# One tap of seven long-convolution blocks moved from VectorE to ScalarE and GpSimd

## Chip, cores and metric

One Trainium2 chip, all 8 cores, each with one sequence of the prompt group and sixteen of the sample group; no core waits for another. The metric is the device time of the slowest core in microseconds. Columns below are elements per partition.

## What is computed

Two layers of a decoder trunk. Each has a SwiGLU FFN, two token mixers side by side from one input projection (a Mamba-2 branch with a state scan, and a short gated convolution), a gated merge, and a second FFN. The change touches the long causal convolution ahead of the scan, over the 2048 channels of x, B and C:

```python
def causal_dwconv(u, buf, w):      # u (B,L,C), buf (B,3,C), w (4,C)
    ext = jnp.concatenate([buf, u], axis=1)
    y = ext[:, 0:L] * w[0]
    for k in range(1, 4):
        y = y + ext[:, k:k + L] * w[k]
    return y, ext[:, L:]

xbc_c, new_buf_xbc = causal_dwconv(xbc, buf_xbc, ssd_conv_w)
xbc_c = jax.nn.silu(xbc_c + ssd_conv_b)
```

## The kernel before

Everything is kept transposed: channels on the 128 partitions, tokens along the columns. A core has five tiles of tokens, four of the prompt with 512 columns (k = 0 to 3) and the sample tile with 128 (`SMP`). The projection is cut into blocks m of 128 channels; the long convolution has 16 of them per tile.

The order of the work is a list of slots, built by `Plan`. Each engine's program (`pe_program`, `act_program`, `dve_program`, `pool_program`, `sp_program`) walks the same list and issues its own part of each slot, with waits on semaphores; each engine works strictly in its own order.

**The x/z stage** is the first part of `Plan.tile` (L220), once per layer and tile: a slot `dt`, then eight times "x block 2b, x block 2b+1, z block b", then `be`. Tile 0 takes the sample tile along, so every one of its slots comes twice, sample first. A slot is a group of eight matmuls (`mixed`, L850) into one PSUM bank: with tiles 1 to 3 the banks go round from 0 to 5; with tile 0 a prompt x block has bank m % 4, a prompt z block bank 4, and every sample x and z group bank 5. A bank is waited for in `bank` (L814) until what read it last has passed: for a prompt x group the last tap (`tap`), for a sample x group ScalarE's `sx`, for a z group its Silu (`zs`). Small matmuls of the cumulative sums (`cum`, at x block 5) and of the sample sequences' decay (`cdb`, at x block 7) stand between tile 0's groups.

What the stage does behind a prompt x group:

- ScalarE (`conv_in`, L1114): `acc[m % 4]` = PSUM x w3, then the last three columns to `hist_x`, which signals `hist`. The four `acc` buffers are halves of `yg` and `E`, and the profile shows them by these names. Behind the group of an odd m from 3 on it also makes the Silus of blocks m-3 and m-2 (`conv_silu`, L1144) into `P` or `Q` (`xc`); those of 14 and 15 come at `be`. Then comes the z slot's Silu (`z_gate`, L1153): `QS` or `PS` for the sample tile, `P` or `Q` for the prompt.
- VectorE (`taps`, L1480) works in pairs, in the slot of the odd block: tap 2 of both blocks (511 columns), tap 1 of both (510), tap 0 of both (509), each `acc += PSUM shifted x w`; the first waits for `hist`. In tiles 1 to 3 an add of three columns (`hc`) per block follows, `carry`. Block m's Silu waits for `tap` in tile 0 and for `carry` elsewhere.
- For a sample x group: ScalarE copies state and block to `p_c` and scales into `ySacc` (`sx`), VectorE adds three taps of 128 columns, GpSimd copies the new state from `p_c` to `csx` (ScalarE waits for that copy two blocks later).
- GpSimd has nothing else in the stages of tiles 1 to 3. In tile 0's stage of layer 0 it also issues the loads of four odd w_in blocks straight into a weight slot (`fly`, from F32 to BF16 on the way), each in the slot after the one that last used the weight slot (`weights` in `pool_program`, L1786), waiting for TensorE's last group of it. There are NSLOT = 5 weight slots `ws`. The other weights of the stage are loaded through SyncE from `wscr`.
- The background steps `da` and `cum2` of VectorE (decay sums, `t_de`) stand in z slots; ScalarE's `cum_out` (L1168), two copies to `p_sg`, waits for `cum2`.

`n_tmp` is two buffers of 512 columns, used by the norms and, as `p_u`, by the short convolution in the stage after. After `be` come the short convolution, the chunks of the scan and the gated outputs (slots `sc` to `wo`).

Of the kernel before, what the change touches and what calls it, by code (L numbers as in the profile page):

```python
# [8 lines left out]
AF = mybir.ActivationFunctionType  # L9
ALU = mybir.AluOpType  # L10
# [18 lines left out]
SMP = 4  # L29
# [14 lines left out]
def X_CW(l, k): return 5 * l + k  # L44
def X_CB(l): return 5 * l + 4
# [458 lines left out]
def build_program(table=None):  # L504
# [52 lines left out]
    def pb(b, n=512, off=0):  # L557
        return psum[:, b * 512 + off:b * 512 + off + n]
# [29 lines left out]
    xbcv = alloc("xbcv", [128, 16, NX], F32)  # L588
# [13 lines left out]
    n_tmp = [alloc(f"n_tmp{i}", [128, 512], F32) for i in range(2)]  # L602
# [40 lines left out]
    acc = [yg[:, 0:4, :], yg[:, 4:8, :], E_t[0][:, 0:4, :], E_t[0][:, 4:8, :]]  # L643
    acc = [a.rearrange("p a b -> p (a b)") for a in acc]
# [62 lines left out]
    def seq3(ap):  # L707
        return ap.rearrange("p (b t) -> p b t", t=LS)
# [4 lines left out]
    def xc(l, m):  # L713
        q = REG[1 - l]
        return q[0][:, m, :] if m < 8 else q[1][:, m - 8, :]
# [36 lines left out]
    def times_rstd_by(nid):  # L752

        l, i, k = nid
        return "app" if (i == 1 and k in (1, 2, 3)) or (i == 2 and k == 2) else "apd"

    def x_key(q):
        return "s" if q == SMP else "p"

# [10 lines left out]
    AT = {(s["kind"], s["l"], s["k"], s["m"]): s["i"] for s in S if s["kind"] in MIXED}  # L770
# [284 lines left out]
    def act_program(e):  # L1055
        ac = Eng(e, sig, True)
# [57 lines left out]
        def conv_in(s):  # L1114
            l, k, m, b, i = s["l"], s["k"], s["m"], s["bank"], s["i"]
            w3 = xbcv[:, m, X_CW(l, 3):X_CW(l, 3) + 1]
            if k == SMP:
                X = EXT[l]
                pv = p_c[m % 2][:, 0:NS * 11].rearrange("p (b t) -> p b t", t=11)
                if m >= 4:  # L1120
                    ac.wait_ge("xss", (l, SMP, m - 4))
                if m >= 2:
                    ac.wait_ge("csx", (l, m - 2))
                    ac.wait_ge("tapS", AT["x", l, SMP, m - 2])
                else:
                    ac.wait_ge("csxl", l)
                ac.wait_ge("px", i)
                ac.acopy(pv[:, :, 0:3], X["csx"][:, m, :, :])
                ac.acopy(pv[:, :, 3:11], seq3(pb(b, 128)))
                ac.act(ySacc[:, m % 4, :], pb(b, 128), AF.Identity, "sx", i, scale=w3)  # L1130
                return
            if m >= 4:
                ac.wait_ge("xsp", (l, k, m - 4))
            elif k > 0:
                ac.wait_ge("yn", ((l, k - 1, 3), 1))
            elif l == 1:
                ac.wait_ge("csp", 0)
            if k > 0 and m == 0:
                ac.wait_ge("hc", (l, k))
            ac.wait_ge("px", i)  # L1140
            ac.act(acc[m % 4], pb(b), AF.Identity, scale=w3)
            ac.acopy(hist_x[:, m, :], pb(b, 3, 509), "hist", i)

        def conv_silu(l, k, m):  # L1144
            cb = xbcv[:, m, X_CB(l):X_CB(l) + 1]
            if k == SMP:
                ac.wait_ge("tapS", AT["x", l, k, m])
                ac.act(EXT[l]["xbcs"][:, m, :], ySacc[:, m % 4, :], AF.Silu, "xss", (l, k, m), bias=cb)
            else:
                ac.wait_ge("carry" if k > 0 else "tap", AT["x", l, k, m])  # L1150
                ac.act(xc(l, m), acc[m % 4], AF.Silu, "xsp", (l, k, m), bias=cb)

        def z_gate(s):  # L1153
# [127 lines left out]
        for s in S:  # L1281
            kind = s["kind"]
# [14 lines left out]
            elif kind == "be":  # L1297
                l, k = s["l"], s["k"]
# [16 lines left out]
            for it in s["bg"]:  # L1315
# [29 lines left out]
                elif step == "f0":  # L1345
                    l = it[1]
# [7 lines left out]
                elif step == "fg":  # L1354
                    k, kc = it[1:]
                    ac.wait_ge("res", (1, 2, k, kc))
                    ac.wait_ge("sqr", ((2, 0, k), kc))
                    x = x_at("g", 1, k)
# [3 lines left out]
    def dve_program(e):  # L1362
# [117 lines left out]
        def taps(s):  # L1480

            l, k, m = s["l"], s["k"], s["m"]
            if m % 2 == 0:
                return
            two = [(q, S[AT["x", l, k, q]]) for q in (m - 1, m)]
            w = lambda q, kk: xbcv[:, q, X_CW(l, kk):X_CW(l, kk) + 1]
            if k == SMP:
                for kk in range(3):
                    for q, t in two:
                        A = seq3(ySacc[:, q % 4, :])  # L1490
                        pv = p_c[q % 2][:, 0:NS * 11].rearrange("p (b t) -> p b t", t=11)
                        if kk == 0:
                            ve.wait_ge("sx", t["i"])
                        else:
                            ve.wait_ge("ts%d" % (kk - 1), t["i"])
                        ve.stt(A, pv[:, :, kk:kk + LS], w(q, kk), A, ALU.mult, ALU.add, ("ts0", "ts1", "tapS")[kk], t["i"])
                return
            for kk in (2, 1, 0):
                d = 3 - kk
                for q, t in two:  # L1500
                    A = acc[q % 4]
                    if kk == 2:
                        ve.wait_ge("hist", t["i"])
                    else:
                        ve.wait_ge("tp%d" % (kk + 1), t["i"])
                    ve.stt(A[:, d:512], pb(t["bank"], 512 - d), w(q, kk), A[:, d:512], ALU.mult, ALU.add, ("tap", "tp1", "tp2")[kk], t["i"])
            if k > 0:
                for q, t in two:
                    ve.wait_ge("hc", (l, k))
                    ve.wait_ge("tap", t["i"])  # L1510
                    ve.tt(acc[q % 4][:, 0:3], acc[q % 4][:, 0:3], hc[:, q, :], ALU.add, "carry", t["i"])
# [134 lines left out]
        for s in S:  # L1646
            kind = s["kind"]
# [31 lines left out]
            elif kind == "sh":  # L1679
                l, k, m = s["l"], s["k"], s["m"]  # L1680
# [6 lines left out]
            elif kind == "sb":  # L1687
                l, k, m = s["l"], s["k"], s["m"]
# [11 lines left out]
            for it in s["bg"]:  # L1700
# [7 lines left out]
                elif step == "fa":  # L1708
                    k, kc = it[1:]
                    ve.wait_ge("rs", (2, 0, k))  # L1710
                    x = x_at("g", 1, k)[:, kc, :]
                    ve.stt(x, x, vecsT[:, kc, V_NFIN:V_NFIN + 1], norm_bufs((2, 0, k))[1][:], ALU.mult, ALU.mult, "fa", (k, kc))
                elif step == "fl":
                    k, kc = it[1:]
# [9 lines left out]
                elif step == "cda":  # L1724
                    l = it[1]
# [12 lines left out]
                elif step == "n":  # L1738
                    c = it[1]
                    l, k, ci = c  # L1740
                    ve.wait_ge("ga", c)
                    normed(yg, lambda m: sz(l)[:, m, 128 * ci:128 * ci + 128], l, "yn", lambda h: (c, h))
                elif step == "f0":
                    l = it[1]
# [3 lines left out]
                elif step == "f2":  # L1748
                    l = it[1]
                    ve.wait_ge("gaS", l)  # L1750
                    normed(ySacc, lambda m: szs(l)[:, m, :], l, "ynS", lambda h: l if h else (l, 0))
                elif step == "qc":
                    l, b = it[1:]
# [32 lines left out]
    def pool_program(e):  # L1786
        po = Eng(e, sig, True)
# [78 lines left out]
        for s in S:  # L1866
            kind, i = s["kind"], s["i"]
            if kind == "x" and s["k"] == SMP:
                l, m = s["l"], s["m"]
                pv = p_c[m % 2][:, 0:NS * 11].rearrange("p (b t) -> p b t", t=11)  # L1870
                po.wait_ge("sx", i)
                po.copy(EXT[l]["csx"][:, m, :, :], pv[:, :, 8:11], "csx", (l, m))
            elif kind == "od":
                l, k, m = s["l"], s["k"], s["m"]
                mv = (EXT[l]["m1s"] if k == SMP else EXT[l]["m1"])[:, m, :]
                po.wait_ge("od", i)
                po.tt(mv, mv, p_c[MERGE[i]][:, 0:NT[k]], ALU.add, "mm", (l, k, m))
            for it in s["bg"]:
                step = it[0]
                if step == "sq" and it[3] == "pool" and it[2]:  # L1880
                    add_square(po, it[1], it[2])
                elif step == "ap" and times_rstd_by(it[1]) == "app" and it[1][2] != SMP:
                    times_factor(po, *it[1:])
                elif step == "cast":
                    l, b = it[1:]
                    po.dma(wscr[l, b], mix_src(l, b), "cv%d" % cast_group(b), (l, b))
                elif step == "set2":
                    po.dma(ident_b[:], ident_in, "ident", 0)
                    po.dma(wdt[:], w_dt.rearrange("l p n -> p l n"), "wdt", 0)
                elif step == "ldt":  # L1890
                    seq_t(*it[1:])
                elif step == "x":
                    seg(it[1], 0)
                elif step == "e0":
                    seg(it[1], 1)
                elif step == "c0":
                    chunk_c(it[1], 0)
                elif step == "c1":
                    chunk_c(it[1], 1)
                elif step == "qa":  # L1900
                    l, b = it[1:]
                    if b + 1 < NS and any(b in r and b + 1 in r for r in SEQS):
                        seq_t(l, b + 1)
                elif step == "qc":
                    l, b = it[1:]
                    if b + 1 < NS and not any(b in r and b + 1 in r for r in SEQS):
                        seq_t(l, b + 1)
                elif step == "fl" and it[2] in (3, 6):
                    scale_last(po, *it[1:])
            for b in due.get(i, ()):  # L1910
                weights(b)
            for w, t in wdue.get(i, ()):
                down(i, w, t)
# [272 lines left out]
```

## Time and profile before

| what | value |
|---|---|
| median of 3 runs | 3742.59 us (3740.45 to 4243.89) |
| profiled execution | 3757.22 us, its span 3755.4 us on the slowest core (core 1) |
| spans of the 8 cores | 3713.7 to 3755.4 us |
| TensorE busy | 3537.4 us, 94% of the span |
| VectorE busy | 1723.0 us, 46% |
| ScalarE busy | 1495.2 us, 40% |
| GpSimd busy | 815.4 us, 22% |

Busy time is the sum of an engine's instructions; TensorE's matmuls overlap and their ends are modelled. In the profile's rows PE is TensorE, DVE is VectorE, ACT is ScalarE, POOL is GpSimd, SP is SyncE, and L12 is line 12 of the kernel. Most lines are helpers' (`stt` L477, `act` L486, `tt` L468, `mm` L489), so instructions are told apart by their tiles, `out<-in`. The chain of waits goes back from the last instruction, at each step to what released it.

### The profile page before, as it was taken

To read this page: it belongs to the slowest core of one execution; us is meant where nothing else is said; L and a number is where in the kernel's file an instruction comes from. 1 tells how busy PE (TensorE), PEld (TensorE's weight loads), DVE (VectorE), ACT (ScalarE), POOL (GpSimd) and SP (SyncE) were. 2 spreads that over 40 slices of the span, in tenths; PEclk is the share of its full clock that TensorE was granted. 3 is DMA by queue.
4 is the path that set the end of the run, shared out by engine and by line. 5 is a ranking of instruction groups with operands and counts; after the bars stand their busy time and mean duration, and the time that the engine had idled before them with its cause. 6 is when DMAs were issued, how large, how long until landed. Compare 5 with 4: busy or idle time off the path is not lost.

```text
span 3755.4 us, 59777 instructions; the slowest of 8 cores (3713.7 to 3755.4 us)
## 1 busy us (share of the span) xinstructions
PE 3537.4 (94%) x22207; PEld 1772.3 (47%) x22207; DVE 1723.0 (46%) x3530; ACT 1495.2 (40%) x2636; POOL 815.4 (22%) x996
## 2 busy tenths in 40 slices
PE   3999999889999998999999999998999999899998
PEld 1445445544444454554445544455444444455443
DVE  3222225757676754323323222286676766432333
ACT  3131214655656663312303212166475756332232
POOL 0010110351515250111101101024252525200000
PEclk9789999999999999999999999999999999999999
DMA  6679775677676545795847768443848564445263
GB/s 130 110 132 154 138 130 126 184 199 243 182 241 191 163 134 120 129 153 92 140 89 118 126 118 151 89 146 109 276 149 266 162 197 141 118 85 99 45 133 84
DMA packets 139493, 543.83 MB, mean 145 GB/s; under 512 B 17712, under 2 KB 19408, under 8 KB 137168
## 3 DMA queue, kind: packets, MB, share of 16 engines
q0 software_dynamic: 54560, 230.81, 37.5%
q1 hardware_dynamic: 84656, 309.20, 24.8%
q8 instruction: 189, 3.10, 0.3%
q14 instruction: 88, 0.72, 0.1%
HBM read 717.43 MB, written 91.05 MB: 215 GB/s over the span
## 4 chain that ended last, share of the span: by engine, by line
PE 75%; DVE 9%; ACT 7%; DMA 5%; issue 4%; POOL 1%; DVEq 0%; SPq 0%; POOLq 0%; ACTq 0%
PE psum L489 74%; DMA ws<-w_ada 2%; DMA ws<-ffn_w_gu 1%; DVE n_tmp L477 1%; ACT L486 1%; ACT E L486 1%; ACT Rb L486 1%; ACT n_tmp L486 1%; DVE E L477 1%; DMA wdq<-ffn_w_down 1%; DVE xdt L468 1%; ACT psum L486 1%; DVE vT L468 1%; ACT P L486 1%; DVE x L477 0%
## 5 line engine op out<-in xcount | busy, mean ns | idle before, releaser
L489 PE MATMUL psum<-P,ws 128*128 128x512 bf16 x5120 | 1184.1, 389 | 49.8 <-ACT P L486 10.9
L489 PE MATMUL psum<-Q,ws 128*128 128x512 bf16 x5120 | 1147.2, 381 | 32.2 <-DVE vT L468 11.0
L489 PEld LDWEIGHTS psum<-P,ws 128*128 128x128 bf16 x5120 | 499.7, 100 | 650.6 <-issue 159.1
L489 PEld LDWEIGHTS psum<-Q,ws 128*128 128x128 bf16 x5120 | 493.7, 98 | 608.0 <-issue 54.0
L468 DVE TENSOR_TENSOR hid<-f_sg,psum 128x512 bf16<-128x512 f32 (+1 forms) x440 | 267.2, 607 | 938.9 <-PE psum L489 892.6
L489 PE MATMUL psum<-hid,wdq 128*128 128x512 bf16 (+1 forms) x3520 | 650.1, 347 | 0.8 <-DMA wdq<-ffn_w_down 0.8
L486 ACT ACTIVATE f_sg<-psum 128x512 f32<-128x512 f32 (+1 forms) x440 | 233.6, 531 | 848.9 <-PE psum L489 848.4
L489 PEld LDWEIGHTS psum<-hid,wdq 128*128 128x128 bf16 x3520 | 314.6, 98 | 331.8 <-issue 1.2
L477 DVE SCALAR_TENSOR_TENSOR x<-psum,modT,x 128x512 f32<-128x512 f32 x192 | 144.0, 750 | 489.4 <-PE psum L489 489.4
L486 ACT ACTIVATE n_tmp<-x 128x512 f32<-128x512 f32 x216 | 133.6, 624 | 227.8 <-DVE x L477 175.2
L468 POOL TENSOR_TENSOR E<-t_ac,Rb 128x512 f32<-128x512 f32 x136 | 140.5, 1058 | 366.0 <-DVE t_de L468 344.6
L486 ACT ACT_TABLE_LOAD x128 | 164.2, 1283 | 135.8 <-DVE xS L468 75.5
L501 POOL DMA_DIRECT2D ws<-ffn_w_gu x176 | 93.8, 537 | 572.7 <-PE psum L489 567.9
L501 POOL DMA_DIRECT2D ws<-w_ada x72 | 39.6, 552 | 713.3 <-PE psum L489 700.8
L486 ACT ACTIVATE Q<-n_tmp,modT 128x512 bf16<-128x512 f32 x96 | 77.3, 812 | 203.4 <-DVE n_tmp L468 168.4
L501 POOL DMA_DIRECT2D wdq<-ffn_w_down x64 | 34.2, 534 | 565.8 <-PE psum L489 549.0
L486 ACT ACTIVATE P<-n_tmp,modT 128x512 bf16<-128x512 f32 x96 | 76.4, 811 | 200.4 <-DVE n_tmp L468 158.8
L477 DVE SCALAR_TENSOR_TENSOR yg<-psum,xbcv,yg 128x511 f32<-128x511 f32 (+2 forms) x192 | 130.7, 740 | 36.3 <-ACT hist_x L483 36.3
L486 ACT ACTIVATE E<-E 128x1024 f32<-128x1024 f32 x136 | 143.4, 1054 | 2.2
L477 DVE SCALAR_TENSOR_TENSOR E<-psum,xbcv,E 128x511 f32<-128x511 f32 (+2 forms) x192 | 130.9, 740 | 25.6 <-ACT hist_x L483 25.6
L489 PE MATMUL psum<-m,ws 128*128 128x512 bf16 x512 | 122.1, 390 | 10.1 <-POOL m L468 4.5
L486 ACT ACTIVATE p_sg<-psum 128x512 f32<-128x512 f32 (+1 forms) x160 | 81.5, 526 | 103.6 <-PE psum L489 103.1
(211 smaller groups left out, 3489.6 us busy)
## 6 DMA issues: line engine op xcount, KB each, us to landing
ws<-wscr SPq DMA_DIRECT2D x336, 512.0 KB, 4.6
ws<-ffn_w_gu POOLq DMA_DIRECT2D x176, 512.0 KB, 9.4
wdq<-ffn_w_down POOLq DMA_DIRECT2D x64, 704.0 KB, 7.8
ws<-w_ada POOLq DMA_DIRECT2D x72, 512.0 KB, 7.3
Rb<-ascr SPq DMA_DIRECT2D x64, 512.0 KB, 5.1
wscr<-w_in POOLq DMA_DIRECT2D x50, 512.0 KB, 13.0
xscr<-x SPq DMA_DIRECT2D x32, 512.0 KB, 7.5
x<-xscr SPq DMA_DIRECT2D x32, 512.0 KB, 9.2
```

What stands on the lines that cost most here:

```text
L468: self.put(self.e.tensor_tensor(out=out, in0=a, in1=b, op=op), name, key)
L477: self.put(self.e.scalar_tensor_tensor(out=out, in0=a, scalar=s, in1=b, op0=op0, op1=op1), name, key)
L486: self.put(self.e.activation(out=out, in_=a, func=func, **kw), name, key)
L489: self.put(self.e.matmul(out, lhsT=lhsT, rhs=rhs, start=start, stop=stop), name, key)
L501: self.put(self.e.dma_start(out=out, in_=a), name, key, 16)
```

## The change

For the prompt tiles, blocks m = 1, 3, 5, 7, 9, 11 and 13 are `lent`. For these, ScalarE makes tap 2's product into `n_tmp[m // 2 % 2]`, between the first product and `hist_x`; VectorE leaves tap 2 out and waits for `hist` at tap 1; GpSimd adds the product into `acc` once VectorE's last step on the block (`tap` in tile 0, `carry` elsewhere) is done, and signals `lent`; the block's Silu waits for that. In GpSimd's order the add stands in the block's own slot, ahead of that slot's background steps and of the weight loads issued behind it.

```diff
--- before.py
+++ after.py
@@ -754,6 +754,10 @@
         l, i, k = nid
         return "app" if (i == 1 and k in (1, 2, 3)) or (i == 2 and k == 2) else "apd"
 
+    def lent(q, m):
+
+        return q != SMP and m % 2 == 1 and m < 15
+
     def x_key(q):
         return "s" if q == SMP else "p"
 
@@ -1139,6 +1143,8 @@
                 ac.wait_ge("hc", (l, k))
             ac.wait_ge("px", i)
             ac.act(acc[m % 4], pb(b), AF.Identity, scale=w3)
+            if lent(k, m):
+                ac.act(n_tmp[m // 2 % 2][:, 0:511], pb(b, 511), AF.Identity, scale=xbcv[:, m, X_CW(l, 2):X_CW(l, 2) + 1])
             ac.acopy(hist_x[:, m, :], pb(b, 3, 509), "hist", i)
 
         def conv_silu(l, k, m):
@@ -1147,7 +1153,7 @@
                 ac.wait_ge("tapS", AT["x", l, k, m])
                 ac.act(EXT[l]["xbcs"][:, m, :], ySacc[:, m % 4, :], AF.Silu, "xss", (l, k, m), bias=cb)
             else:
-                ac.wait_ge("carry" if k > 0 else "tap", AT["x", l, k, m])
+                ac.wait_ge("lent" if lent(k, m) else ("carry" if k > 0 else "tap"), AT["x", l, k, m])
                 ac.act(xc(l, m), acc[m % 4], AF.Silu, "xsp", (l, k, m), bias=cb)
 
         def z_gate(s):
@@ -1499,7 +1505,9 @@
                 d = 3 - kk
                 for q, t in two:
                     A = acc[q % 4]
-                    if kk == 2:
+                    if lent(k, q) and kk == 2:
+                        continue
+                    if kk == (1 if lent(k, q) else 2):
                         ve.wait_ge("hist", t["i"])
                     else:
                         ve.wait_ge("tp%d" % (kk + 1), t["i"])
@@ -1870,6 +1878,10 @@
                 pv = p_c[m % 2][:, 0:NS * 11].rearrange("p (b t) -> p b t", t=11)
                 po.wait_ge("sx", i)
                 po.copy(EXT[l]["csx"][:, m, :, :], pv[:, :, 8:11], "csx", (l, m))
+            elif kind == "x" and lent(s["k"], s["m"]):
+                l, k, m = s["l"], s["k"], s["m"]
+                po.wait_ge("carry" if k > 0 else "tap", i)
+                po.tt(acc[m % 4][:, 1:512], acc[m % 4][:, 1:512], n_tmp[m // 2 % 2][:, 0:511], ALU.add, "lent", i)
             elif kind == "od":
                 l, k, m = s["l"], s["k"], s["m"]
                 mv = (EXT[l]["m1s"] if k == SMP else EXT[l]["m1"])[:, m, :]
```

## Rows read from the trace of the kernel before

**Rows 1.** the chain that ended last, its shares by engine (page, part 4).

```profile
PE 75%; DVE 9%; ACT 7%; DMA 5%; issue 4%; POOL 1%; DVEq 0%; SPq 0%; POOLq 0%; ACTq 0%
```

**Rows 2.** windows, tile 0's and tile 1's x/z stage, layer 0 (columns as named in the first line).

```profile
core 1: us, PE busy (x) PEld busy (x) DVE busy (x) ACT busy (x) POOL busy (x), PEclk, DMA share, GB/s
613.00:676.00 63.00, 61.27 (x439) 35.05 (x440) 47.14 (x101) 45.61 (x132) 7.42 (x23) 0.97 0.74 185
856.00:906.00 50.00, 48.61 (x267) 23.07 (x267) 35.71 (x75) 31.38 (x65) 0.00 (x0) 1.00 0.93 291
```

**Rows 3.** chain of waits, tile 0's x/z stage, layer 0 (start us, us, what).

```profile
617.77 0.69 ACT yg L486
...
627.06 10.95 PE psum L489 x82
638.11 10.57 PE psum L489 x80
648.70 0.69 ACT yg L486
649.44 1.23 ACT Q L486 x2
650.98 4.52 PE psum L489 x32
655.52 0.69 ACT E L486
```

**Rows 4.** timeline of ScalarE, tile 0, layer 0 (start, us, engine, line, what, idle before).

```profile
636.68 0.73 ACT L483 COPY p_sg<-psum 16x128 f32<-16x128 f32 x2 [0.20 <-DVE t_de L468]
...
655.52 0.69 ACT L486 ACTIVATE E<-psum,xbcv 128x512 f32<-128x512 f32 x1 [0.29 <-PE psum L489]
656.11 0.15 ACT L483 COPY hist_x<-psum 128x3 f32<-128x3 f32 x1
656.15 1.34 ACT L486 ACTIVATE Q<-yg,xbcv 128x512 bf16<-128x512 f32 x2
657.39 0.27 ACT L486 ACTIVATE QS<-psum 128x128 bf16<-128x128 f32 x1
```

**Rows 5.** timeline of TensorE, tile 0, layer 0.

```profile
653.60 1.89 PE L489 MATMUL psum<-P,ws 128*128 128x512 bf16 x8
655.32 0.61 PE L489 MATMUL psum<-PS,ws 128*128 128x128 bf16 x8
655.77 1.89 PE L489 MATMUL psum<-P,ws 128*128 128x512 bf16 x8
657.80 0.61 PE L489 MATMUL psum<-PS,ws 128*128 128x128 bf16 x8
```

**Rows 6.** chain of waits, tile 0's x/z stage, layer 1.

```profile
2474.09 0.69 ACT yg L486
```

**Rows 7.** chain of waits, x/z stages of tiles 1 and 2, layer 0.

```profile
879.40 19.17 PE psum L489 x88
...
1035.90 52.45 PE psum L489 x316
```

**Rows 8.** timeline of ScalarE, tile 1, layer 0.

```profile
893.41 0.69 ACT L486 ACTIVATE yg<-psum,xbcv 128x512 f32<-128x512 f32 x1 [0.99 <-PE psum L489]
```

**Rows 9.** timeline of VectorE, tile 1, layer 0.

```profile
894.18 3.37 DVE L477 SCALAR_TENSOR_TENSOR yg<-psum,xbcv,yg 128x511 f32<-128x511 f32 x5 [0.95 <-ACT hist_x L483]
```

**Rows 10.** groups of GpSimd by form (busy us, mean ns, idle before).

```profile
L468 POOL TENSOR_TENSOR n_acc<-n_acc,n_tmp 128x512 f32<-128x512 f32 x40 | 50.7, 1268 | 78.0 <-ACT n_tmp L486 77.5
...
L468 POOL TENSOR_TENSOR x<-x,f_acc 128x512 f32<-128x512 f32 x2 | 3.4, 1732 | 34.6 <-ACT f_acc L486 34.6
```

**Rows 11.** groups of VectorE by form.

```profile
L468 DVE TENSOR_TENSOR n_acc<-n_acc,n_tmp 128x512 f32<-128x512 f32 x95 | 65.4, 688 | 22.6 <-ACT n_tmp L486 22.1 <-DVE n_acc L468 0.2
...
L468 DVE TENSOR_TENSOR x<-x,f_acc 128x512 f32<-128x512 f32 x6 | 5.8, 1037 | 2.2 <-ACT f_acc L486 2.2
```

**Rows 12.** timeline of GpSimd, tile 0, layer 0.

```profile
649.22 0.53 POOL L501 DMA_DIRECT2D ws<-w_in  x1 [1.09 <-PE psum L489]
```

**Rows 13.** DMA issues by line, 600 to 780 us (KB each, median us to landing).

```profile
ws<-w_in POOLq DMA_DIRECT2D x12, 512.0 KB, 6.7
```

## The prediction

> **What bounds the kernel now.** I read the chain of waits first: TensorE holds 75% of the span, VectorE 9%, ScalarE 7% [rows 1]. A VectorE instruction removed is therefore worth nothing by itself; what counts is what the chain of the stage touched runs through. That stage is the x/z stage: all x groups of a tile with the z groups between them, one per layer and tile, eight in all. The stretches of tile 0 and tile 1 [rows 2] show two kinds. In tile 1 (50 us) ScalarE is busy 31 us and VectorE 36 us. In tile 0, which takes the sample tile along (63 us), ScalarE is busy 45.6 us and VectorE 47.1 us; neither is full, so only the order of the waits can tell.
>
> For tile 0 I took the chain through the stage [rows 3]. The reader is to see a loop of 6.82 us from one odd prompt block to the next (648.70 to 655.52): TensorE 4.52 us, then ScalarE's first product of the odd block, its carry of three columns (a gap of 0.05 us in this view), two Silus (`Q` x2, 1.23 us), and TensorE again. ScalarE's own timeline [rows 4] says why: behind block 11 it issues product (655.52), `hist_x` (656.11), two Silus (656.15) and then the sample tile's Silu of z (`QS`, 657.39). The next sample x group shares PSUM bank 5 with that z group, so TensorE may start it only when `QS` is through: 657.39 + 0.27 = 657.66, and it starts at 657.80. TensorE's own work is done earlier [rows 5]: a group of eight 512-column matmuls takes 1.72 us from its start to the start of the next (653.60 to 655.32; the 1.89 us of its record has a modelled tail), so the z group begun at 655.77 is through at 657.49, and TensorE stands idle for 0.31 us. The 0.14 us from the end of `QS` to 657.80 is the signal's way. So in this loop ScalarE, not VectorE, ends last. VectorE is nowhere in it.
>
> In tiles 1 to 3 the chain is TensorE alone: 88 matmuls for 19.17 us, in another tile 316 in a row for 52.45 us [rows 7]. ScalarE waits 0.99 us for TensorE before an odd block's product [rows 8], and VectorE waits 0.95 us for `hist_x` in each pair of blocks [rows 9].
>
> **The change, part by part.** It touches 7 blocks x 4 tiles x 2 layers = 56 blocks.
>
> *Removed from VectorE:* one tap of 511 columns per block. Five taps in a row take 3.37 us [rows 9], 0.67 us each: 56 x 0.67 = 38 us of VectorE time. None is on the chain, so I value it at nothing, with one exception. In tile 0 ScalarE waits 0.20 us for VectorE's `t_de` behind block 5's taps (636.68) [rows 4], and TensorE's next sample group follows that. VectorE comes there earlier; the gain is at most those 0.20 us, once a layer: -0.4 us. At the end of each stage, where the chain does pass through VectorE's taps, the last pair (14, 15) isn't changed.
>
> *Added to ScalarE:* one product of 511 columns from PSUM with a scale per partition, the form of the one ahead of `hist_x`. That one is 0.69 us alone, and the next instruction starts 0.59 us behind it (655.52 to 656.11) [rows 4]: 0.59 us each, 56 x 0.59 = 33 us in all. It stands ahead of `hist_x`, so the odd block's taps, the two Silus and the z Silu behind it all move by 0.59 us.
> - Tiles 1 to 3 (42 of them): ScalarE's 0.99 us waits [rows 8] cover it, and on VectorE three taps are left after `hist_x` instead of five (the two of the even block go ahead of it), so it ends 0.59 - 2 x 0.67 = 0.75 us earlier. Cost 0. Without that cover it would be 42 x 0.59 = 25 us.
> - Tile 0 (14 of them): the Silu of z is the last to arrive. Where the loop shows, at blocks 1 (617.77), 3, 9 (648.70), 11 (655.52) and 13, TensorE is already waiting, so all 0.59 us counts. At blocks 5 and 7 the chain stays on TensorE for 10.95 and 10.57 us [rows 3], since the cumulative sums and the decay of the sample sequences put extra small matmuls between the z group and the odd block; this is over 1 us of room, and I value them at nothing. Layer 1 has the same loop at 2474.09 [rows 6]. So 5 x 0.59 x 2 = 5.9 us.
>
> *Added to GpSimd:* an add with two SBUF inputs of 511 columns. The nearest row is `n_acc<-n_acc,n_tmp` at 1.27 us [rows 10]. The Silu of a lent block now waits for it, and it runs one odd slot later. The taps end some 2.1 us after the odd block's `hist_x`, the add some 3.5 us after, and the Silu is wanted about 5.2 us (the pair's period, three groups of 1.72) plus 0.67 us for the Silu ahead of it after: over 2 us of room in tiles 1 to 3, more in tile 0. Cost 0; if the add took twice its row, still 0.
>
> *Queued behind the new GpSimd wait:* in tiles 1 to 3 nothing but the scan's `seg`, which waits for the stage's end anyway. In tile 0 the copies of the sample tile's state, which ScalarE wants two blocks later, and in layer 0 the loads of w_in straight into the weight slots. The one of 649.22 [rows 12] now stands behind block 9's add and goes out near 654.1. Such a load lands after 6.7 us [rows 13]: 660.8. Its slot is first wanted by block 14's sample group, one period of 6.82 us behind the group of 657.80 [rows 5]: 664.6, by then moved back by some 2 us. Room 4 us or more: cost 0. The DMAs are the same ones in the same order.
>
> *Contention.* At the end of the kernel VectorE and GpSimd share the `x<-x,f_acc` operation, two SBUF inputs each: 1037 ns on VectorE and 1732 ns on GpSimd, where a two-input add otherwise takes 688 and 1268 ns [rows 10, 11]. The taps read one input from PSUM and one from SBUF. Undisturbed, GpSimd's adds cost nothing; stretched like those rows, each add would add some 0.35 us to one VectorE tap, which the 0.95 us wait swallows. The Trainium skill ("GPSIMD Engine Reference", section Specifications) says that GpSimd shares its SBUF interfaces with VectorE and that contention comes with two-port modes or two SBUF inputs; by it only the sample tile's taps of tile 0 would be stretched, by the other reading all of them.
>
> **The sum.** -0.4 + 5.9 = +5.5 us. The profiled execution took 3757.2 us (span 3755.4), so 3762.7 us; against the median of 3742.6 the profiled one is 0.4% long, and the same 5.5 us on the median give 3748.1 us. A delay in tile 0 isn't taken back later: each following load is issued when TensorE frees a slot, so it moves with it.
>
> **Rivals.**
> - *It costs nothing.* If the 0.3 us in which TensorE idles were set by something else, or a later transfer bound the path whatever TensorE does, the product would vanish: 3742.6. For it: the loop's margin is thin. Against: TensorE is ready at 657.49 and starts 0.14 us behind `QS`, and the loop repeats in both layers.
> - *VectorE was the bound after all (faster).* Bank release by the last tap would then set TensorE's pace, and every lent block would give 0.67 us: -38 us, 3705. Against: 0.95 us of wait in each pair, and the unbroken TensorE chain. A milder form, only the 0.2 us waits given back and the product hidden: 3742.
> - *ScalarE becomes the bound in all tiles (slower).* 56 x 0.59 = +33 us: 3776. For it: ScalarE is 63% busy in tile 1's stage. Against: 0.99 us before the odd product and as much before the even one. It decides only if ScalarE's load per pair passes the 5.2 us of the pair.
> - *The weight loads come late (slower).* GpSimd issues the four w_in loads of tile 0's stage, those behind a lent block, up to 5 us later. It decides where a load takes over 11 us instead of 6.7; one that takes 15 us stops TensorE for about 4 us, three of them for 12: 3760.
> - *Contention beyond the waits:* taps stretched by half in tile 0 as well, so that the last pair starts late: about 14 x 0.35 = +5 us more, 3753.
>
> **How the numbers follow.** Chances: forecast 0.62, nothing 0.18, VectorE bound 0.03, ScalarE bound everywhere 0.03, weight loads 0.07, contention 0.07. The nothing case and the noise of a single median reach down to 3736, the late loads up to 3762; that leaves out the two far cases. A measurement of this kernel tells about 2% (75 us) from no change; no case reaches that, so within 2% gets 0.98, with 0.01 for what I have not thought of on either side.
>
> **What would show it.** Right: in tile 0 the period from odd block to odd block goes from 6.82 to 7.41 us for blocks 3, 9, 11 and 13, with TensorE's chain of about 10.9 us round blocks 5 and 7 unchanged; tile 0's stage is 2.7 to 3 us longer in both layers, that of tiles 1 to 3 equal to 0.3 us; VectorE's busy time is 38 us lower, ScalarE's 33 to 38 us higher, GpSimd's 71 us higher (56 x 1.27). Wrong: tile 0's period unchanged, so ScalarE was not last; any stage of tiles 1 to 3 moved; a wait of TensorE for `ws<-w_in`; a Silu waiting for GpSimd's add.

## The result, and the profile after

The ratio of the changed kernel to the one before is 1.0043 [1.0023, 1.0062], about 16 us longer (9 to 23). The first four runs of the changed kernel had a median of 3818.16 us (3753.63 to 3921.06) beside 3744.65 for the kernel before. In some executions, of either kernel, the cores of a die (0 to 3 or 4 to 7) were granted a lower clock and took some per cent longer; the ratios leave those executions out, and the core means in the table below take only dies whose four cores were all granted 0.986 or more. The profiled execution took 3767.71 us (span 3765.8 on core 5), the one of before 3757.22.

The page's busy times of the kernel after:

```profile
PE 3540.5 (94%) x22207; PEld 1771.1 (47%) x22207; DVE 1711.9 (45%) x3474; ACT 1526.3 (41%) x2692; POOL 886.3 (24%) x1052
```

Before, VectorE had 1723.0, ScalarE 1495.2 and GpSimd 815.4. So GpSimd got 70.9 us and ScalarE 31.1, a little under the 33 to 38 forecast, but VectorE gave up only 11.1 where 38 was forecast. The shares of the chain that ended last hardly moved [rows 1]:

```profile
PE 75%; DVE 8%; ACT 7%; DMA 5%; issue 4%; POOL 1%; DVEq 0%; SPq 0%; ACTq 0%; POOLq 0%
```

The window of tile 0's x/z stage, layer 0 (it answers to the first of [rows 2]):

```profile
core 5: us, PE busy (x) PEld busy (x) DVE busy (x) ACT busy (x) POOL busy (x), PEclk, DMA share, GB/s
621.10:686.70 65.60, 61.68 (x446) 35.61 (x446) 49.67 (x95) 49.78 (x143) 16.50 (x31) 0.97 0.68 171
```

ScalarE's share of it went from 72% (45.61 of 63.00 us) to 76%, and VectorE's hardly changed (75% to 76%). Neither is full.

The chain of waits through tile 0's stage, to be read beside [rows 3] (start us, us, what):

```profile
635.39 21.36 PE psum L489 x162
656.77 0.69 ACT yg L486
657.46 0.58 ACT n_tmp L486
...
659.63 4.52 PE psum L489 x32
664.17 0.69 ACT E L486
```

Two things are to be seen. The loop is there as before, with the new product (`n_tmp`, 0.58 us) in it: 656.77 to 664.17 is 7.40 us, where it was 6.82. And round blocks 5 and 7 TensorE now runs for 21.36 us without a break, where the chain had two pieces, 10.95 and 10.57, with 0.1 us between them behind ScalarE's wait for VectorE's `t_de` [rows 4]. The chain of layer 1 has the same loop (it answers to [rows 6]; 2482.87 to 2490.27):

```profile
2482.87 0.69 ACT yg L486
...
2490.27 0.69 ACT E L486
```

ScalarE's timeline behind block 11 (it answers to [rows 4]), and TensorE's ([rows 5]); columns start, us, engine, line, what, idle before:

```profile
664.17 0.69 ACT L486 ACTIVATE E<-psum,xbcv 128x512 f32<-128x512 f32 x1 [0.29 <-PE psum L489]
664.76 0.68 ACT L486 ACTIVATE n_tmp<-psum,xbcv 128x511 f32<-128x511 f32 x1
665.33 0.16 ACT L483 COPY hist_x<-psum 128x3 f32<-128x3 f32 x1
665.37 1.35 ACT L486 ACTIVATE Q<-yg,xbcv 128x512 bf16<-128x512 f32 x2
666.60 0.28 ACT L486 ACTIVATE QS<-psum 128x128 bf16<-128x128 f32 x1
```

```profile
664.42 1.89 PE L489 MATMUL psum<-P,ws 128*128 128x512 bf16 x8
667.03 0.61 PE L489 MATMUL psum<-PS,ws 128*128 128x128 bf16 x8 [0.72 <-ACT QS L486]
```

`QS` starts 2.43 us behind the first product instead of 1.87. The sample x group starts 2.61 us behind the z group instead of 2.03, and what was 0.31 us of idle TensorE (2.03 less the 1.72 of a group), hidden in the record by the modelled tail, is now 0.89 us and shows as a wait of 0.72 for ScalarE's `QS`.

In tile 1 the cover held. ScalarE ([rows 8]) and VectorE ([rows 9]):

```profile
899.72 0.69 ACT L486 ACTIVATE yg<-psum,xbcv 128x512 f32<-128x512 f32 x1 [0.99 <-PE psum L489]
900.30 0.68 ACT L486 ACTIVATE n_tmp<-psum,xbcv 128x511 f32<-128x511 f32 x1
...
903.17 0.69 ACT L486 ACTIVATE E<-psum,xbcv 128x512 f32<-128x512 f32 x1 [0.42 <-PE psum L489]
```

```profile
898.76 1.53 DVE L477 SCALAR_TENSOR_TENSOR yg<-psum,xbcv,yg 128x511 f32<-128x511 f32 x2 [0.62 <-ACT hist_x L483]
901.06 2.06 DVE L477 SCALAR_TENSOR_TENSOR yg<-psum,xbcv,yg 128x510 f32<-128x510 f32 x3 [0.77 <-ACT hist_x L483]
```

ScalarE waits 0.99 us ahead of the odd product and, with the new one behind it, 0.42 ahead of the next even one: TensorE still sets the pace. The w_in loads land as before (6.9 us against 6.7, [rows 13]):

```profile
ws<-w_in POOLq DMA_DIRECT2D x12, 512.0 KB, 6.9
```

To set whole stages side by side I use the copies to `hist_x` on ScalarE, one per block. The first of a tile's stage is block 0's, the last block 15's. In layer 1 they stood at these times, before on core 1 and after on core 5 (tile 0's first and last, tile 1's last, tile 2's first):

```profile
2441.11 0.17 ACT L483 COPY hist_x<-psum 128x3 f32<-128x3 f32 x1
...
2495.15 0.15 ACT L483 COPY hist_x<-psum 128x3 f32<-128x3 f32 x1
...
2717.72 0.15 ACT L483 COPY hist_x<-psum 128x3 f32<-128x3 f32 x1
...
2861.17 0.15 ACT L483 COPY hist_x<-psum 128x3 f32<-128x3 f32 x1
```

```profile
2448.99 0.17 ACT L483 COPY hist_x<-psum 128x3 f32<-128x3 f32 x1
...
2505.66 0.15 ACT L483 COPY hist_x<-psum 128x3 f32<-128x3 f32 x1
...
2725.84 0.15 ACT L483 COPY hist_x<-psum 128x3 f32<-128x3 f32 x1
...
2869.28 0.15 ACT L483 COPY hist_x<-psum 128x3 f32<-128x3 f32 x1
```

Tile 0's stage is 56.67 us long instead of 54.04, and the stretch behind tile 1 143.44 instead of 143.45. The same reading of every kernel, in layer 1 on its least disturbed core, good to 0.03 us (in every profile, the one of before too, some cores are 1 to 2 us longer in tile 0). The last column is the mean span of the four cores of a die, less that of the kernel before in the same timing, with a 95% interval:

| kernel | tile 0, blocks 0 to 15 | loop at 3, 9, 11 | behind tile 1 | ratio to before, slowest core | core mean less before, us |
|---|---|---|---|---|---|
| before | 54.04 | 6.82 | 143.45 | | |
| after | 56.67 | 7.40 | 143.44 | 1.0043 [1.0023, 1.0062] | none |
| after_again | 56.67 | 7.40 | 143.44 | 1.0021 [1.0010, 1.0031] | 4.0 [1.7, 5.9] |
| tiles_1_to_3 | 54.04 | 6.82 | 143.45 | 1.0022 [0.9992, 1.0052] | -1.0 [-2.6, 0.6] |
| tile_0_only | 56.67 | 7.40 | 143.44 | 1.0013 [1.0002, 1.0023] | 6.3 [3.8, 8.4] |
| tap_dropped | 53.79 | 6.82 | 143.43 | 0.9995 [0.9984, 1.0007] | 0.4 [-1.5, 2.1] |
| product_alone | 57.10 | 7.40 | 143.44 | none | 4.6 [0.2, 8.9], two dies |
| product_twice | 59.55 | 7.98 | 143.44 | none | 10.6 [9.0, 12.0] |
| z_first_before | 52.83 | 6.52 | 143.44 | 0.9995 [0.9983, 1.0007] | -2.6 [-4.3, -1.1] |
| z_first_after | 53.15 | 6.52 | 143.44 | 0.9993 [0.9981, 1.0006] | -1.1 [-2.5, 0.1] |
| add_twice | 56.67 | 7.40 | 143.44 | none | 6.9, one die |
| tap_15_dropped | 54.04 | 6.82 | 142.13 | 0.9972 [0.9940, 1.0004] | -12.2 [-13.4, -10.9] |
| lend_14 | 54.18 | 6.82 | 142.39 | 0.9979 [0.9944, 1.0015] | -8.8 [-10.2, -7.5] |
| lend_14_z_first | 52.97 | 6.52 | 142.40 | 0.9989 [0.9961, 1.0017] | -9.8 [-11.7, -7.9] |

The stages of tiles 1 and 2 are 38.94 and 38.20 us in all of these. In layer 0 tile 0's stage went from 54.06 us (core 6) to 56.68 (cores 0, 4 and 6), the same 2.6 us. The mechanism is therefore worth 2 x 2.63 = 5.3 us. The first ratio asks for at least 8.6, so the experiments had two questions: whether the mechanism is what the prediction said, and where the rest is.

The slowest core's time hangs on whichever core was disturbed most; a mean over four cores does not, and its intervals are about 2 us to either side. The choice of 0.986 matters little to it: with 0.980 or 0.987 as the least clock, `after_again` is 6.4 or 4.8 us above before and `tile_0_only` 5.9 or 5.8.

### The profile page after: what moved, and what is told of

The parts are those of the page before. It is cut to its first block, busy times and chain, and to the rows that moved or that the text cites. A ratio compares the mean times of both kernels' runs of the same rounds, so it can differ in the third digit from the quotient of the medians.

```text
span 3765.8 us, 59833 instructions; the slowest of 8 cores (3715.4 to 3765.8 us)
## 1 busy us (share of the span) xinstructions
PE 3540.5 (94%) x22207; PEld 1771.1 (47%) x22207; DVE 1711.9 (45%) x3474; ACT 1526.3 (41%) x2692; POOL 886.3 (24%) x1052
## 4 chain that ended last, share of the span: by engine, by line
PE 75%; DVE 8%; ACT 7%; DMA 5%; issue 4%; POOL 1%; DVEq 0%; SPq 0%; ACTq 0%; POOLq 0%
PE psum L489 75%; DMA ws<-w_ada 2%; DMA ws<-ffn_w_gu 1%; DVE n_tmp L477 1%; ACT L486 1%; ACT E L486 1%; ACT n_tmp L486 1%; ACT Rb L486 1%; DVE E L477 1%; DMA wdq<-ffn_w_down 1%; ACT psum L486 1%; DVE xdt L468 1%; POOL m L468 1%; DVE vT L468 1%; DVE x L477 0%
## 5 line engine op out<-in xcount | busy, mean ns | idle before, releaser
L489 PE MATMUL psum<-Q,ws 128*128 128x512 bf16 x5120 | 1147.9, 381 | 33.7 <-DVE vT L468 10.9
L477 DVE SCALAR_TENSOR_TENSOR yg<-psum,xbcv,yg 128x509 f32<-128x509 f32 (+2 forms) x160 | 112.7, 743 | 43.6 <-ACT hist_x L483 42.5
L477 DVE SCALAR_TENSOR_TENSOR E<-psum,xbcv,E 128x510 f32<-128x510 f32 (+2 forms) x168 | 117.0, 741 | 33.7 <-ACT hist_x L483 32.8
```

The source lines that it names most:

```text
L477: self.put(self.e.scalar_tensor_tensor(out=out, in0=a, scalar=s, in1=b, op0=op0, op1=op1), name, key)
L489: self.put(self.e.matmul(out, lhsT=lhsT, rhs=rhs, start=start, stop=stop), name, key)
```

## The experiments

**The same kernel again**, and its two halves. `after_again` has no edit; the other two change one line:

```diff
-        return q != SMP and m % 2 == 1 and m < 15
+        return q != SMP and q > 0 and m % 2 == 1 and m < 15      # tiles_1_to_3
+        return q == 0 and m % 2 == 1 and m < 15                  # tile_0_only
```

> The changed kernel once more, with more rounds, since its first ratio (1.0043, interval 1.0023 to 1.0062) is 16 us where the stages add up to 5.3. Theory A (the whole cost is ScalarE's product in tile 0, 5 x 0.59 us less 0.3 a layer): ratio 1.0014, tile 0's stage longer by 2.6 us in both layers, every other stretch equal. Theory B (some 10 us more are lost outside tile 0's stage, by loads, the clock or the add): ratio 1.004 again, and a stretch outside that stage that is longer on the least disturbed core too.

> The change in tiles 1 to 3 alone: 42 of the 56 blocks, tile 0 as before. Theory A: no stage longer or shorter by over 0.1 us on the least disturbed core, ratio 1.000, ScalarE's waits for TensorE ahead of the odd block take the product. Rival, ScalarE the bound in every tile: +25 us, ratio 1.007. Rival, VectorE the bound: up to -28 us, 0.9925. Theory B with its place in these tiles: 1.003.

> The change in tile 0 alone: 14 of the 56 blocks. Theory A: tile 0's stage is longer by 2.6 us in both layers, as with the full change, ratio 1.0014, loop of 7.41 us. Theory B with its place in tiles 1 to 3: the same stage, but a ratio lower than the full change's by 0.003.

The cost is 8 us [4, 12] by the second timing, with 5.3 inside its interval and the first ratio's 16 outside. All of the 2.63 us per layer came with `tile_0_only`, whose ratio says +4.9 us [1, 9]. `tiles_1_to_3` left every stage as it was; its ratio is too wide to say anything about the rest. The core means are tighter: 4.0 us [1.7, 5.9] for the whole change and 6.3 [3.8, 8.4] for tile 0's part of it, both with 5.3 inside, and -1.0 [-2.6, 0.6] for tiles 1 to 3.

**The tap gone and nothing in its place.** Without product, add and their wait (the computation leaves out tap 2 of the 56 blocks):

```diff
-            if lent(k, m):
-                ac.act(n_tmp[m // 2 % 2][:, 0:511], pb(b, 511), AF.Identity, scale=xbcv[:, m, X_CW(l, 2):X_CW(l, 2) + 1])
```

> Leaves out tap 2 of the 56 blocks altogether: no product on ScalarE, no add on GpSimd, VectorE does two taps on them. Theory A (VectorE is off the path): 38 us less VectorE work give at most 0.2 us a layer in tile 0 and nothing in tiles 1 to 3, ratio 0.9999. Rival, VectorE the bound: up to -38 us, ratio 0.990, every stage shorter by 4.7 us.

VectorE's tap is worth 0.25 us a layer, all of it at block 5 (the step from block 5 to 7 goes from 8.87 to 8.62 us), and nothing in the loop or in tiles 1 to 3. The core mean moved by 0.4 us [-1.5, 2.1]. The rival in which VectorE was the bound falls here.

**The product and nothing else**, in tile 0: VectorE does all three taps again, GpSimd adds nothing (the product isn't used).

```diff
-                ac.wait_ge("lent" if lent(k, m) else ("carry" if k > 0 else "tap"), AT["x", l, k, m])
+                ac.wait_ge("carry" if k > 0 else "tap", AT["x", l, k, m])
```

> Tile 0 only: ScalarE makes the product ahead of hist_x, but nothing uses it; VectorE does all three taps and GpSimd adds nothing. Stage of tile 0 from block 0's hist_x to block 15's: 54.0 us before, 56.7 with the change (least disturbed core). Theory A (the product's place in ScalarE's order is the whole cost): 56.9 to 57.1 us, the product's 5 x 0.59 without the 0.25 us that VectorE's relief gave back at block 5. Rival, the Silu's wait for GpSimd's add or the add behind the loads costs something: 54.0 to 56.5.

57.10 us: 3.06 above before. The loop is 7.40 us, as with the whole change. Block 5 now loses 0.16 us instead of winning 0.25, and ScalarE's timeline there shows it waiting for VectorE's `t_de` for 0.36 us, where it was 0.20 ([rows 4], and the same in layer 1):

```profile
2446.39 0.73 ACT L483 COPY p_sg<-psum 16x128 f32<-16x128 f32 x2 [0.36 <-DVE t_de L468]
```

**The product twice**, in tile 0, the second one into a buffer that is free:

```diff
+                ac.act(y_sq[:, 4 * (m // 2 % 2):4 * (m // 2 % 2) + 4, :].rearrange("p a b -> p (a b)")[:, 0:511], pb(b, 511), AF.Identity, scale=xbcv[:, m, X_CW(l, 2):X_CW(l, 2) + 1])
```

> Tile 0 only, the change with a second, unused product behind the first. Theory A: each of blocks 1, 3, 9, 11 and 13 costs 1.18 us, and the room behind blocks 5 and 7 (some 1.3 and 1.1 us) just takes it: stage 59.6 to 59.8 us, loop 8.0 us, ratio 1.0029. Rival (a fixed cost per lent block, not ScalarE's length): 56.7 to 57.5 us.

59.55 us: another 2.88, five steps of 0.575. ScalarE's timeline (layer 1) shows the step of one product from start to start, and the loop of 7.98 us (2446.67 to 2454.65):

```profile
2446.67 0.69 ACT L486 ACTIVATE E<-psum,xbcv 128x512 f32<-128x512 f32 x1 [0.29 <-PE psum L489]
2447.26 0.68 ACT L486 ACTIVATE n_tmp<-psum,xbcv 128x511 f32<-128x511 f32 x1
2447.83 0.69 ACT L486 ACTIVATE y_sq<-psum,xbcv 128x511 bf16<-128x511 f32 x1
2448.39 0.17 ACT L483 COPY hist_x<-psum 128x3 f32<-128x3 f32 x1
...
2454.65 0.69 ACT L486 ACTIVATE yg<-psum,xbcv 128x512 f32<-128x512 f32 x1 [0.29 <-PE psum L489]
```

Blocks 5 and 7 hid the second product as they had hidden the first: the steps from 5 to 7 and from 7 to 9 are 8.62 and 8.22 us with one product and with two. The traces give 2 x 5.51 = 11.0 us over the kernel before, and the core mean says 10.6 [9.0, 12.0].

**The z Silu ahead of the two Silus.** If the last to arrive is `QS`, the two Silus in front of it (1.23 us) are what the loop pays for, and they can go behind it. In tile 0 of both kernels their place moves from the odd x slot to behind the sample z gate:

```diff
-                if s["m"] % 2 == 1 and s["m"] > 1:
+                if s["m"] % 2 == 1 and s["m"] > 1 and s["k"] != 0:
...
+                if s["k"] == SMP and s["m"] > 0:
+                    for m in (2 * s["m"] - 2, 2 * s["m"] - 1):
+                        conv_silu(s["l"], 0, m)
```

> The kernel before with one reordering on ScalarE in tile 0: the two block Silus stand behind the sample tile's Silu of z instead of ahead of it. Theory A (TensorE idles 0.31 us at blocks 3, 9, 11 and 13 because that z Silu comes last): the idle times go, the loop falls from 6.82 to 6.51 us, stage 52.8 us instead of 54.0, ratio 0.9994. Rival (something else holds TensorE's sample group back): 54.0 us.

> The changed kernel with the same reordering. Theory A: the product now lies in front of a z Silu that has 1.2 us of room, so it costs nothing at blocks 3 to 13 and 0.59 us at block 1, where a table load stands in the way: stage 53.1 to 53.4 us instead of 56.7, ratio against the kernel before 0.9996. If the product costs ScalarE's time anyway: 55.5 us or more.

In the kernel before, `PS` (the z Silu here) now starts 0.63 us behind the odd product, long before TensorE has finished the prompt's z group, and TensorE's groups follow each other without idle time: 2459.56 to 2461.28 is the 1.72 us of a full group. ScalarE, then TensorE:

```profile
2459.31 0.69 ACT L486 ACTIVATE E<-psum,xbcv 128x512 f32<-128x512 f32 x1 [0.29 <-PE psum L489]
...
2459.94 0.29 ACT L486 ACTIVATE PS<-psum 128x128 bf16<-128x128 f32 x1
2460.11 1.34 ACT L486 ACTIVATE P<-yg,xbcv 128x512 bf16<-128x512 f32 x2
...
2465.83 0.69 ACT L486 ACTIVATE yg<-psum,xbcv 128x512 f32<-128x512 f32 x1 [0.29 <-PE psum L489]
```

```profile
2459.56 1.89 PE L489 MATMUL psum<-Q,ws 128*128 128x512 bf16 x8
2461.28 0.61 PE L489 MATMUL psum<-QS,ws 128*128 128x128 bf16 x8
```

The loop falls to 6.52 us, which is TensorE's own, and with the change in it stays 6.52: the new product is free there, as in tiles 1 to 3. What is left of the change is 52.83 to 53.15: block 1's product still costs its 0.575 us, since a table load of 1.28 us, and not a pair of Silus, stands ahead of the z Silu there, and block 5 gives 0.25 back. The ratios, -2 us [-6, +3] and -3 us [-7, +2], fit the 1.2 and 0.9 us per layer that the traces show and don't exclude zero. The core mean excludes it for the first, -2.6 [-4.3, -1.1] where the traces give -2.4, and not for the second, -1.1 [-2.5, 0.1] where they give -1.8.

**GpSimd's add doubled** in all 56 blocks (a second add of the same size ahead of the real one, into a free buffer):

```diff
+                po.tt(y_sq[:, 4 * (m // 2 % 2):4 * (m // 2 % 2) + 4, :].rearrange("p a b -> p (a b)")[:, 0:511], acc[m % 4][:, 1:512], n_tmp[m // 2 % 2][:, 0:511], ALU.add)
```

> The change in all its 56 blocks, with a second, unused add of the same size on GpSimd ahead of each of its adds. Theory A (the add has over 2 us of room everywhere): tile 0's stage 56.7 us as with the change, those of tiles 1 to 3 38.9 and 38.2 us as before. If the add were near the path, each lent block's Silu would come 1.2 us later and the stages grow by up to 1 us per pair.

Tile 0's stage stayed at 56.67 us, tiles 1 and 2 at 38.94 and 38.20, and its one execution took 3768.89. So each of GpSimd's adds had room for another 1.26 us.

**Where a VectorE tap does count.** [rows 9] and the chain say that the only place where taps stand on the path is behind the last pair: block 15's last Silu waits for them. First block 15's tap 2 is left out with nothing in its place. Then block 14 is lent in full, VectorE does its two taps (and in tiles 1 to 3 its `carry` add) ahead of block 15's three, and no other block is lent:

```diff
-        return q != SMP and m % 2 == 1 and m < 15
+        return q != SMP and m == 15      # tap_15_dropped; product, add and their wait removed
+        return q != SMP and m == 14      # lend_14
...
+            if lent(k, m - 1):
+                steps = [(1, 0), (0, 0), (2, 1), (1, 1), (0, 1)]      # (tap, block of the pair)
```

> Leaves out tap 2 of block 15 alone, in all eight stages (8 taps instead of the 56 of tap_dropped), nothing in its place. Theory A read to its end: VectorE is on the path only behind the last pair, so this is where a tap counts: from block 15's hist_x to the next tile's first one 1.35 us less in tiles 1 to 3 (143.4 to 142.1 us), 0.67 us less in tile 0; in all -9 us, ratio 0.9975. If VectorE counts nowhere: 143.4 us and 1.000.

> The kernel before with the change's means used on block 14 alone, the even block of the last pair, in all eight stages, and VectorE doing block 14's two taps first and then block 15's three. Expected: in tiles 1 to 3 the table load behind Silu 15 starts some 1.0 us earlier (143.4 to 142.4 us), in tile 0 some 0.5 us; -7 us, ratio 0.998. If the add's latency eats it: 143.4 us or more.

> lend_14 with the sample tile's Silu of z ahead of the block Silus in tile 0. The two gains stand in different places, so they add: tile 0's stage 52.8 us, the stretch behind it as in lend_14, -9.5 us in all, ratio 0.9975.

Before, on ScalarE at the end of tile 1's stage in layer 0, the last Silu waits 1.79 us for VectorE, and the load of the table follows 5.01 us behind block 15's `hist_x` (899.18), as it does in layer 1:

```profile
902.84 1.33 ACT L486 ACTIVATE Q<-E,xbcv 128x512 bf16<-128x512 f32 x2 [1.79 <-DVE E L468]
904.19 1.28 ACT L486 ACT_TABLE_LOAD   x1
```

In `lend_14`, the same place in layer 1: 3.97 us (2694.44 to 2698.41), since block 14 is through with two taps on VectorE and the add beside block 15's three:

```profile
2694.44 0.15 ACT L483 COPY hist_x<-psum 128x3 f32<-128x3 f32 x1
...
2696.59 0.72 ACT L486 ACTIVATE P<-E,xbcv 128x512 bf16<-128x512 f32 x1 [0.28 <-POOL E L468]
2697.67 0.72 ACT L486 ACTIVATE P<-E,xbcv 128x512 bf16<-128x512 f32 x1 [0.35 <-DVE E L468]
2698.41 1.28 ACT L486 ACT_TABLE_LOAD   x1
```

The stretch behind the tile is 1.05 us shorter (142.39 against 143.45), and `lend_14_z_first` has both gains in its trace. In tile 0, where 0.5 us was expected, `lend_14` gains nothing: the table load follows block 15's `hist_x` 4.89 us behind instead of 5.00, and the stage itself is 0.14 us longer. In the slowest core's time none of the three is told from the kernel before: their intervals all hold 1. The core means do tell them apart: -12.2 us [-13.4, -10.9], -8.8 [-10.2, -7.5] and -9.8 [-11.7, -7.9]. The traces add up to -8.9, -6.3 and -8.7 (`tap_15_dropped` has 1.31 us less behind each of tiles 1 to 3 and 0.53 behind tile 0), so the gains are shown in the time as well, and the 1 to 3 us beyond the traces' sum stay open.

## Why the prediction was right or wrong

*Within 2%: held.* The range of 3736 to 3762 holds the time of before plus the mechanism (5.3 us), plus the second timing's 8 us, and plus the first ratio's 16 us (3759).

*The loop of tile 0 is bounded by ScalarE's z Silu: shown.* One product more lengthens it by 0.575 us, two by 1.15, and with `QS` put ahead of the two Silus the product costs nothing in it. At block 1 the same wait is reached another way than the prediction told, through a table load and not through two Silus. The term was 0.59 us a step and measured 0.575, five steps a layer: 5.75 us of 5.9.

*Blocks 5 and 7 hide their product, block 5 gives 0.2 us back: shown.* It was 0.25 us, by `tap_dropped` and by the changed kernel alike, a little over the bound of 0.20. Stage: +2.63 us measured, 2.7 to 3 forecast.

*Tiles 1 to 3 cost nothing: shown for the stages* (38.94 and 38.20 throughout). *The add and the later w_in loads cost nothing: shown*, with the add doubled, with no Silu that waits for an add in the changed kernel's trace, and with loads that still land in 6.9 us and that TensorE never waits for in tile 0's stage.

*VectorE's busy time 38 us lower, a miss:* 11. Two things were left out. A tap that follows directly on one of the same block loses its overlap (it starts 0.77 to 0.80 us behind it, not 0.65 to 0.67): before, the six taps of a pair took 0.74 us for the one ahead of `hist_x` and 3.37 for the five behind it [rows 9], 4.11 in all; now five take 1.53 and 2.06, 3.59 in all. A lent block gives VectorE 0.52 us, not 0.67: 56 x 0.52 = 29. And GpSimd's adds stretched other VectorE instructions by some 18 us (last section). 29 - 18 = 11, as measured. None is on the path, so the miss cost no time. ScalarE's 31.1 us, for 33 to 38, is the smaller step: 56 x 0.575 = 32.2.

*Contention, a miss in its form:* "each add would add some 0.35 us to one VectorE tap". The taps that read PSUM weren't stretched at all (one of 511 columns that follows a wait took 0.749 to 0.753 us before, and 0.749 to 0.751 beside an add), and instructions with two SBUF inputs were held until the add was through, some 1 us. The prediction's other reading, by which only the sample tile's taps would be stretched, had the kind right and the list too short: `t_da` and the copies of tile 0 were held too. Neither is on the path.

*The size:* 5.5 us forecast and 5.3 measured for the mechanism. By the slowest core's time the same kernel was 16 us [9, 23] and then 8 [4, 12] longer, and 5.3 is inside the second interval only; by the core means it was 4.0 [1.7, 5.9] longer, and with tile 0's part alone 6.3 [3.8, 8.4]. The 16 us rest on two executions of the changed kernel, 3753.63 and 3767.71 us, and in the second the core that set the time was granted 0.979, while the four cores of the other die took 3715.4 to 3747.2 us at 0.986 to 0.991. So nothing beyond the mechanism is needed to explain the time, and a further cost of a microsecond or two isn't excluded: the stages of tiles 1 to 3 and the stretches behind tiles 1 and 2 are equal to 0.03 us, but the remaining long stretches differ between the cores of one run by more than that. Also not tried: the lent product behind the z Silu, since ScalarE and VectorE would then read one PSUM bank with nothing to order them.

## What to carry to other kernels

Ask of each engine not how busy it is, but which instruction in its queue releases the bank that TensorE waits for: here ScalarE was 72% busy in the stage, and every instruction put ahead of the releasing one still cost its full step from start to start. Then look first at what already stands ahead of it and could go behind, since that made the added product free in the loop. Take work off an engine where it stands last (the last pair before a stage's end), not where it waits in every round, and expect single microseconds in 3750 to be seen in the trace, and in a mean over undisturbed cores, but not in the time of the slowest core.

## What the runs showed of the hardware

GpSimd's add, with two SBUF inputs, holds a VectorE instruction with two SBUF inputs until it is through. Groups of VectorE by form before and after (busy us, mean ns, idle before):

```profile
L477 DVE SCALAR_TENSOR_TENSOR ySacc<-p_c,xbcv,ySacc 128x128 f32<-128x128 f32 x96 | 29.1, 353 | 29.4 <-ACT ySacc L486 29.4
...
L468 DVE TENSOR_TENSOR t_da<-t_dt,a_row 128x64 f32<-128x64 f32 x6 | 1.4, 225 | 0.2
```

```profile
L477 DVE SCALAR_TENSOR_TENSOR ySacc<-p_c,xbcv,ySacc 128x128 f32<-128x128 f32 x96 | 37.1, 438 | 30.6 <-ACT ySacc L486 30.3
L468 DVE TENSOR_TENSOR t_da<-t_dt,a_row 128x64 f32<-128x64 f32 x6 | 7.5, 1256 | 0.2
L480 DVE COPY E<-t_da 128x1024 f32<-128x1024 f32 x2 | 3.1, 1555 | 0.0
```

A product of 64 columns went from 225 to 1256 ns, in all six of its places, and the sample tile's taps from 353 to 438 ns in the mean (10 of the 96 ran beside an add and took 1151 ns in the mean, the others 355). The timelines put the two side by side in tile 1, GpSimd and VectorE:

```profile
870.36 1.25 POOL L468 TENSOR_TENSOR yg<-yg,n_tmp 128x511 f32<-128x511 f32 x1 [14.26 <-DVE yg L468]
```

```profile
870.44 1.26 DVE L468 TENSOR_TENSOR t_da<-t_dt,a_row 128x64 f32<-128x64 f32 x1
```

The product starts 0.08 us behind the add and ends 0.09 us behind it. In `tiles_1_to_3`, which has adds in those tiles only, the six stay at 1257 ns, while the sample taps are back at 354 and the two products of tile 0 at 242 (1262 with the whole change):

```profile
L468 DVE TENSOR_TENSOR t_da<-t_dt,a_row 128x80 f32<-128x80 f32 x2 | 0.5, 242 | 0.1
```

With `add_twice` the mean of the sample taps is 471 ns, and with `product_alone` 354. A copy with one SBUF input, two of 1024 columns, went from 682 to 1555 ns, and the two `t_da` of tile 0 from 242 to 1262. Together 8.0 us for the sample taps, 6.1 and 2.0 for `t_da` and 1.7 for the copies: 18 us. The long taps, one input in PSUM and one in SBUF, run through an add undisturbed. The Trainium skill ("SBUF — State Buffer", section Who interferes with whom) has this as an exclusive lock on a pair of ports: the first to issue holds it for its whole instruction and blocks the other, copies can take part, and a VectorE instruction with at most one SBUF input outside the two-port modes doesn't contend. The trace agrees in each of the three. It is no free move, then, to hand GpSimd an add: it was free here because VectorE had waits to lose.
